# Attention on one core: scores given ahead of the turn, sums taken from the exponential, inverses spread by products

## What was changed

The low part of the query gets a stack of its own, copied by DMA into both halves, so that both score products go over 128 rows. The scores of tile n+2 stand ahead of the turn of tile n, a third buffer of probabilities is there, and VectorE adds the bias two tiles ahead. The exponential also gives each row's sum; VectorE inverts the 128x4 sums of a block; TensorE spreads them over the partitions by four products of a broadcast column with the identity, into the bank from which ScalarE has just copied the block's values. VectorE multiplies the two. The value table loses its columns of ones. The value weights of the sparse heads are loaded later, the sparse values are made in the banks of the turns, ahead of the turn of step 67, and the buffers of masks, slopes and the gate have moved; slopes of later heads are made from those two heads earlier.

```diff
@@ class Stacks @@
-        self.sets = [[core.view_r(6 + 16 * s + 4 * k, 1, L)[:, 0, :] for k in range(4)] for s in range(2)]
+        self.sets = [[core.view_r(6 + 24 * s + 4 * k, 1, L)[:, 0, :] for k in range(6)] for s in range(2)]
...
-        dst, src = (mixt.lo[:, p, :], mixt.raw[:, p, :]) if k else (mixt.hi[:, p, :], mixt.before[:, p, :])
-        nc.vector.tensor_tensor(dst, src, self.sets[p % 2][2 * k].bitcast(F32), ALU.subtract).then_inc(S["pair_lo"].sem, 1)
+        dst, src = (mixt.lo[:, p, :], mixt.raw[:, p, :]) if k else (self.sets[p % 2][2], mixt.before[:, p, :])
+        nc.vector.tensor_tensor(dst, src, self.sets[p % 2][4 * k].bitcast(F32), ALU.subtract).then_inc(S["pair_lo"].sem, 1)
...
-        q0, q1, k0, k1 = (part.bitcast(F32) for part in self.sets[p % 2])
+        q0, q1, l0, l1, k0, k1 = (part.bitcast(F32) for part in self.sets[p % 2])
...
+        sp.wait_ge(S["pair_lo"].sem, S["pair_lo"].at(2 * p + 1))
+        sp.dma_start(l1[64:P, :], l0[64:P, :]).then_inc(S["odd_copied"].sem, 16)
+        sp.dma_start(l1[0:64, :], l0[64:P, :]).then_inc(S["odd_copied"].sem, 16)
...
+        sp.dma_start(l0[64:P, :], l0[0:64, :]).then_inc(S["even_copied"].sem, 16)
...
-        rows, tile = slice(64 * e, 64 * e + 64), slice(i * P, (i + 1) * P)
-        q, k, low = self.sets[p % 2][e], self.sets[p % 2][2 + e], self.mixt.hi[:, p, :]
-        w = (i + 1) * P
+            pe.wait_ge(S["even_copied"].sem, S["even_copied"].at(48 * (p + 1)))
+        q, low, k = (self.sets[p % 2][2 * part + e] for part in range(3))
+        w, tile = (i + 1) * P, slice(i * P, (i + 1) * P)
         for a in range(0, w, BANK):
             b = min(a + BANK, w)
             out = self.core.psum[:, bank + a // BANK, 0:b - a]
             nc.tensor.matmul(out, q[:, tile], k[:, a:b], start=True, stop=False)
-            last = nc.tensor.matmul(out, low[rows, tile], k[rows, a:b], start=False, stop=True)
+            last = nc.tensor.matmul(out, low[:, tile], k[:, a:b], start=False, stop=True)
         return last
@@ phase_attention @@
-    probs = [core.view(178 + 4 * s, L) for s in range(2)]
-    biases = [core.view(186 + 4 * s, L) for s in range(2)]
-    turned = [core.view3(54, 4, BANK), core.view3(38, 8, BANK)]
-    halves = [core.view(64, L), core.view(CKVT_KB, L)]
-    masked = lambda n: core.view(158, BANK) if n in (FIRST + 1, FIRST + 3) else halves[n % 2]
-    inverse, mdist, gate = core.view(62, BANK), core.view(203.75, L), core.view(GA1_KB, D)
-    stat = core.tiny2[:, 0:16]
+    probs = [core.view(178 + 4 * s, L) for s in range(3)]
+    biases = [core.view(190, L), core.view(198, L)]
+    turned = [core.view3(150, 4, BANK), core.view3(54, 8, BANK)]
+    narrow, wide = [core.view(202.25, 384), core.view(158, BANK)], [core.view(198, L), core.view(CKVT_KB, L)]
+    masked = lambda n: (narrow if n < FIRST + 4 else wide)[n % 2]
+    mdist, gate = core.view(203.75, L), core.view(22, BANK)
+    slanted = [biases[0], mdist]
+    least, total, inverse = core.tiny2[:, 0:16], core.tiny2[:, 16:32], core.tiny2[:, 32:48]
...
-                    last = nc.tensor.transpose(ps[:, 4 + j // 4, (j % 4) * P:(j % 4 + 1) * P], probs[n % 2][:, j * P:(j + 1) * P], core.ident)
+                    last = nc.tensor.transpose(ps[:, 4 + j // 4, (j % 4) * P:(j % 4 + 1) * P], probs[n % 3][:, j * P:(j + 1) * P], core.ident)
...
-                column = 192 * (h % DENSE // 2) + 64 * (h % 2)
+                column = P * (h % DENSE // 2)
...
+            def sums(m):
+
+                pe.wait_ge(S["dve_free"].sem, S["dve_free"].at(m + 1))
+                pe.wait_ge(S["x_ready"].sem, S["x_ready"].at(m + 1))
+                for c in range(4):
+                    one = inverse[:, 4 * (m % 4) + c:4 * (m % 4) + c + 1].to_broadcast([P, P])
+                    last = nc.tensor.matmul(ps[:, 6 + m % 2, c * P:(c + 1) * P], one, core.ident, start=True, stop=True)
+                last.then_inc(S["col_ready"].sem, 1)
...
-                    nc.tensor.matmul(ps[:, 6 + t % 2, :], ckvt[:, t * P:(t + 1) * P], wuv, start=True, stop=True).then_inc(S["aux2_done"].sem, 1)
+                    nc.tensor.matmul(ps[:, 4 + t % 2, :], ckvt[:, t * P:(t + 1) * P], wuv, start=True, stop=True).then_inc(S["aux2_done"].sem, 1)
...
-            for n in range(N + 4):
+            for n in range(N + 8):
+                if n + 2 < N:
+                    scores(n + 2)
+                if n == FIRST + 3:
+                    values(2 * DENSE - 1, 3)
+                    sparse_values()
                 if n < N:
                     turns(n)
-                if n + 2 < N:
-                    scores(n + 2)
                 for m in range(blocks):
-                    if 1 <= n - ends[m] <= 4:
+                    if 1 <= n - ends[m] <= 4 and not (m == 2 * DENSE - 1 and n == FIRST + 3):
                         values(m, n - ends[m] - 1)
-                if n == FIRST + 3:
-                    sparse_values()
+                if n - 6 in ended:
+                    sums(ended[n - 6])
...
-                if n >= 2:
-
-                    dve.wait_ge(S["tr_done"].sem, S["tr_done"].at(n - 1))
+                if n >= 3:
+
+                    dve.wait_ge(S["tr_done"].sem, S["tr_done"].at(n - 2))
                 b = masked(n)[:, 0:w] if h >= DENSE else biases[h % 2][:, L - w:L]
 
-                nc.vector.tensor_tensor_reduce(out=probs[n % 2][:, 0:w], in0=pair(n, w), in1=b, scale=-SCALE, scalar=3.0e38,
-                                               op0=ALU.add, op1=ALU.min, accum_out=stat[:, n % 16:n % 16 + 1]).then_inc(S["dve_done"].sem, 1)
+                nc.vector.tensor_tensor_reduce(out=probs[n % 3][:, 0:w], in0=pair(n, w), in1=b, scale=-SCALE, scalar=3.0e38,
+                                               op0=ALU.add, op1=ALU.min, accum_out=least[:, n % 16:n % 16 + 1]).then_inc(S["dve_done"].sem, 1)
+
+            def inverted(m):
+                four = slice(4 * (m % 4), 4 * (m % 4) + 4)
+                dve.wait_ge(S["act_done"].sem, S["act_done"].at(ends[m] + 1))
+                if m >= 4:
+
+                    dve.wait_ge(S["col_ready"].sem, S["col_ready"].at(m - 3))
+                nc.vector.reciprocal(inverse[:, four], total[:, four]).then_inc(S["dve_free"].sem, 1)
 
             def divided(m):
                 h, b = m // 2, m % 2
-                rows, sums = slice(64 * (h % 2), 64 * (h % 2) + 64), slice(64 - 64 * (h % 2), P - 64 * (h % 2))
-                dve.wait_ge(S["aux_done"].sem, S["aux_done"].at(m + 1))
-                if m >= 1:
-
-                    dve.wait_ge(S["row_ready"].sem, S["row_ready"].at(m))
-                nc.vector.reciprocal(inverse[rows, :], ps[sums, 6 + m % 2, :]).then_inc(S["dve_chain"].sem, 1)
-                dve.wait_ge(S["dve_chain"].sem, S["dve_chain"].at(m + 1))
-                nc.vector.tensor_tensor(mixt.raw[rows, h // 2, b * BANK:(b + 1) * BANK], ps[rows, 6 + m % 2, :], inverse[rows, :], ALU.mult).then_inc(S["row_ready"].sem, 1)
+                rows, cols = slice(64 * (h % 2), 64 * (h % 2) + 64), slice(b * BANK, (b + 1) * BANK)
+                dve.wait_ge(S["col_ready"].sem, S["col_ready"].at(m + 1))
+                raw = mixt.raw[rows, h // 2, cols]
+                nc.vector.tensor_tensor(raw, ps[rows, 6 + m % 2, :], raw, ALU.mult).then_inc(S["row_ready"].sem, 1)
...
             biased(0)
-            for n in range(N + 6):
-                if n + 1 < N:
-                    biased(n + 1)
+            biased(1)
+            for n in range(N + 10):
+                if n + 2 < N:
+                    biased(n + 2)
                 if n < N:
                     h, i = steps[n]
                     if h % 2 == 0 and h // 2 + 1 < HEADS // 2 and i in (4, 5):
                         stacks.low(dve, h // 2 + 1, i - 4)
-                if n - 2 in finished_at and finished_at[n - 2] // 2 % 2 == 1:
-                    low(finished_at[n - 2])
-                if n in finished_at:
-                    divided(finished_at[n])
-                if n == N + 5:
-                    low(blocks - 1)
+                if n - 2 in ended:
+                    inverted(ended[n - 2])
+                if n - 7 in ended:
+                    divided(ended[n - 7])
+                if n - 9 in ended and ended[n - 9] // 2 % 2 == 1:
+                    low(ended[n - 9])
...
-                nc.scalar.activation(probs[n % 2][:, 0:w], probs[n % 2][:, 0:w], ACT.Exp, scale=-1.0, bias=stat[:, n % 16:n % 16 + 1]).then_inc(S["act_done"].sem, 1)
+                one = slice(n % 16, n % 16 + 1)
+                nc.scalar.activation(probs[n % 3][:, 0:w], probs[n % 3][:, 0:w], ACT.Exp, scale=-1.0, bias=least[:, one], accum_out=total[:, one]).then_inc(S["act_done"].sem, 1)
...
+            def kept_out(m):
+                h, b = m // 2, m % 2
+                rows, cols = slice(64 * (h % 2), 64 * (h % 2) + 64), slice(b * BANK, (b + 1) * BANK)
+                act.wait_ge(S["aux_done"].sem, S["aux_done"].at(m + 1))
```

(97 more changed lines are left out.)

3 lines of the change are left out of this document (1 added, 2 removed).

## The program it belongs to

```python
# dense head: a bias table holds log(multiplicity) - slope * distance
p = softmax(q @ k.T * 64**-0.5 + bias_h, axis=-1)      # 1024 x 1024, causal
out_h = p @ v_h                                        # 1024 x 64
# sparse head: latent queries and keys of rank 128, expanded values
score = sum_h w[t, h] * relu(q_idx[t, h] . k_idx[s])   # top 256 causal keys per row
p = softmax(q_lat @ c_kv.T * 64**-0.5 - slope * dist, only the selected keys)
out_h = (p @ c_kv) @ w_uv[h]
x = x + ga1 * (concat(out) @ w_out)
```

## Where the time went without the edit

| what | value |
|---|---|
| time, median of 3 runs | 3891.51 us (3889.76 to 3893.95) |
| profiled execution | 3891.9 us, span 3890.1 us |
| TensorE (PE) busy | 3525.0 us, 91% |
| VectorE (DVE) busy | 1913.2 us, 49% |
| ScalarE (ACT) busy | 1094.5 us, 28% |
| GpSimd (POOL) busy | 560.7 us, 14% |
| mean granted TensorE clock | 0.944 |
| first and last start of the line that adds the bias (L3292) | 2580.6 and 3002.8 us |

### One profiled run, no edit

One profiled execution on the slowest core, in us unless ns is written; L12 is line 12 of the kernel. 1 busy time (PEld: TensorE's weight loads), 2 busy tenths in 40 slices (PEclk: granted clock), 3 DMA queues, 4 the chain that ended last, 5 costly groups with the idle time before them and its releaser, 6 DMA issues. The chain is left out here.

```text
span 3890.1 us, 39586 instructions
## 1 busy us (share of the span) xinstructions
PE 3525.0 (91%) x15200; PEld 2739.0 (70%) x15200; DVE 1913.2 (49%) x2838; ACT 1094.5 (28%) x1710; POOL 560.7 (14%) x393
## 2 busy tenths in 40 slices
PE   7999788889788898999999998888889889999998
PEld 5776567657577586888888767755455768888886
DVE  4325444567441434555544549679666332424244
ACT  3222333233331222221112441134455221111112
POOL 0003364620100001100001200000045210000000
PEclk8999899889899999999999999988899989999999
DMA  3132332310231013322222202022111311111111
GB/s 115 71 101 83 112 116 76 119 62 1 95 87 60 12 49 108 109 92 97 93 86 76 76 11 60 30 58 54 41 25 28 119 38 44 54 43 54 43 54 54
DMA packets 221268, 263.18 MB, mean 68 GB/s; under 512 B 16827, under 2 KB 149844, under 8 KB 219074
## 3 DMA queue, kind: packets, MB, share of 16 engines
q1 hardware_dynamic: 221124, 261.22, 21.2%
HBM read 218.89 MB, written 29.18 MB: 64 GB/s over the span
## 5 line engine op out<-in xcount | busy, mean ns | idle before, releaser
L192 PE MATMUL psum<-rounded,rounded 128*128 128x512 f32 (+2 forms) x3936 | 1547.5, 393 | 181.3 <-POOL rounded L935 35.7
L193 PE MATMUL psum<-rounded,rounded 128*128 128x512 f32 (+2 forms) x3936 | 1537.3, 391 | 0.0
L194 PE MATMUL psum<-rounded,rounded 128*128 128x512 f32 (+2 forms) x3936 | 1536.3, 390 | 0.0
L192 PEld LDWEIGHTS psum<-rounded,rounded 128*128 128x128 f32 x3936 | 752.2, 191 | 359.3 <-POOL rounded L935 37.8
L194 PEld LDWEIGHTS psum<-rounded,rounded 128*128 128x128 f32 x3936 | 750.9, 191 | 153.2
L193 PEld LDWEIGHTS psum<-rounded,rounded 128*128 128x128 f32 x3936 | 752.1, 191 | 149.7 <-issue 0.2
L2714 DVE TENSOR_TENSOR plain<-psum,plain 128x512 f32<-128x512 f32 x432 | 288.6, 688 | 111.8 <-PE psum L194 110.1
L2725 DVE TENSOR_TENSOR plain<-psum,plain 128x512 f32<-128x512 f32 x44 | 30.4, 692 | 438.5 <-ACT plain L2634 438.5
L3091 DVE TENSOR_SCALAR_CACHE_REDUCE plain<-plain,plain 128x384 bf16<-128x384 f32 (+2 forms) x204 | 181.9, 942 | 1.3
L2706 DVE TENSOR_TENSOR rounded<-plain,rounded 128x512 fp32r<-128x512 f32 x108 | 96.4, 892 | 173.8 <-ACT rounded L2623 173.7
L3230 PE MATMUL psum<-plain,plain 128*128 128x512 f32 (+3 forms) x384 | 168.3, 551 | 0.9 <-ACT plain L3346 0.9
(11 more groups left out here) (299 smaller groups left out, 3595.0 us busy)
## 6 DMA issues: line engine op xcount, KB each, us to landing
plain<-in_ff_w_dram SPq DMA_DIRECT2D x64, 512.0 KB, 5.5
plain<-in_w_ada_dram SPq DMA_DIRECT2D x96, 256.0 KB, 3.3
plain<-in_w_gu_dram SPq DMA_DIRECT2D x44, 512.0 KB, 4.9
plain<-in_w_in_dram SPq DMA_DIRECT2D x36, 512.0 KB, 3.8
plain<-in_c_fwd_dram SPq DMA_DIRECT2D x64, 256.0 KB, 2.6
rounded<-rounded SPq DMA_DIRECT2D x48, 256.0 KB, 3.3
plain<-in_w_down_dram SPq DMA_DIRECT2D x22, 512.0 KB, 3.6
fold<-plain SPq DMA_DIRECT2D x8, 1024.0 KB, 4.7
```

Source lines behind the costliest of these rows:

```text
L192: nc.tensor.matmul(out, wh, xh, start=first, stop=False)
L193: nc.tensor.matmul(out, wh, xl, start=False, stop=False)
L194: return nc.tensor.matmul(out, wl, xh, start=False, stop=last)
```

## Measured

New time over old: 0.9768, so faster.

The changed kernel takes 3802.22 us (median of 4 runs, 3802.05 to 3805.19) against 3892.73 us before: a ratio of 0.9768, with an interval of 0.9751 to 0.9785.

A forecast was written before the change was run, and what follows sets the result against it. VectorE and TensorE were taken to set the pace by turns. Savings of 33 us in the first 4.6 heads, some 15 in the other 11.4 and perhaps 3 at the refill made 51 us: 3840 us, range 3813 to 3867.

The forecast's parts named there:

- the small terms: Gains forecast outside the first 4.6 heads: some 15 us over the other 11.4, perhaps 3 us at the sparse heads.
- the term without a price: Second score product over 128 rows: expected to change little, since its columns stay as many; no us were given.
- The stretch with the bisection: First 4.6 heads, about 160 us: VectorE loses nine reciprocals, 30 us, nearly all on the path; 33 us with TensorE's clock.
- In the other heads: Other 11.4 heads: idle time shrinks while products are added, 1.2 to 1.5 us gained each, some 15 us.
- 3 at the refill: Refill at the sparse heads: saves perhaps 3 us.
- The 4 us: TensorE's idle time per head in the other 11.4 heads, claimed to shrink from 4 us to 1.
- The second score product has as many columns as before: Score products in TensorE: with columns unchanged, going over 128 rows was claimed to change little; no us were given.
- The spread sums: TensorE's four added products per block, two blocks per head: about 1.7 us per head by spacing, at most 2.3.
- Giving scores first and a third buffer: Scores before the turns, plus another probability buffer: claimed to let a late VectorE be absorbed; no separate size.
- TensorE's clock recovers a little: First 4.6 heads, granted clock 0.84: a little recovery, counted with 30 us of reciprocals to make 33 us.

## Afterwards

### Why the prediction had the direction right and the size wrong

**The main cause.** The 32 reciprocals of 64x512 that left VectorE are the larger of the two causes of the 90.5 us. Put back alone, in the changed kernel, they made it 3889.3 us, 87 us slower; put back where the second score product went over 64 rows, they cost 60 us (3908.6 against 3848.5). They cost time in all heads, beside the bisection and behind it: put back alone, they lengthened the first five heads by 26 us and the ten behind them by 49.5 us. (Some 13 of the 87 us came behind the last turn, where the kernel before had not paid them.) Each took VectorE for 3.36 us and the product behind it for 0.69 us while a tile had 2.4 to 2.9 us (19.4 to 23.2 us per head of eight tiles); scores, exponential and turn of the next tiles stood behind it. TensorE then idled 85 us in fifteen heads, against 32 in the changed kernel, and its clock was 0.93 there, against 0.98. 26 of the 87 us came by way of ScalarE, which waited in order for the divided block (3862.9 us when that wait, and the subtraction behind it, came two tiles later). The rest is put down to VectorE's own time by what is left: in that run exponentials waited 95.5 us for its bias, against 29.6 in the changed kernel, and value products 21.8 us for the bank under division. The Trainium skill, page "TensorE: Matmul & The Clock Gate", section "Architectural detail: the array is 16× 32×32, not 1× 128×128", says that ScalarE and VectorE take their instructions strictly in order; the trace agrees, with 71.7 us in 16 waits of ScalarE for the divided block where the reciprocals were put back.

**The second cause, on top of it.** With VectorE out of the way TensorE's stream is the limit, and that stream was shortened by the second score product over 128 rows: with 64 rows put back alone the kernel took 3848.5 us, 46 us more. The two gains overlap: with the reciprocals standing, the 128 rows were worth 19 us.

**The step that failed.** The prediction put the 128 rows at next to nothing, and they were worth 46 us. With them taken back, the rest of the change gained 44 us (3892.7 to 3848.5), and 51 had been forecast for it. So the reciprocals and the small terms were priced about right in sum, and the term without a price was as large as the rest together.

**Point by point.**

- *The stretch with the bisection gives 33 us, since nine reciprocals leave a VectorE that is nearly full.* The first five heads lost 35 us, but that this fits is partly luck: 10 of the 35 are the 128 rows, and with 64 rows put back it was 25. The count was off too: the 163 us up to the end of the bisection hold 46 tiles, 5.75 heads, not 4.6.
- *In the other heads only 4 us of idle time each are to be had, 1.8 us of products are added, about 15 us in all, and 3 at the refill.* That makes 18 us; the ten heads behind the fifth gave 54. With 64 rows put back they gave 22, so the miss is in the rows. The 4 us were misread as well: they came of taking the spacing of TensorE's passes, about 19 us per head, as a floor. In the late head of 23.28 us TensorE was busy for 21.33 and idle for 1.95 (the 1.85 us that were read as idle belong to the loading of weights; the passes behind it idled 1.3 us). After the change that head took 19.43 us with 18.37 busy, the added products in it. What fell was above all the passes' own time, which had been held to be fixed.
- *The second score product has as many columns as before, so its 128 rows change little.* Wrong, as said: 46 us. Products of 512 columns stood 0.41 to 0.43 us apart before; 0.24 us of that was streaming and 0.19 us the load of weights, uncovered. In the late heads it is 22.8 us with 64 rows and 19.4 to 19.9 with 128, about 3 us per head.
- *The spread sums cost 1.7 us per head.* So the passes show: eight of 0.107 us per block, two blocks per head. No run took them out, so what they cost in the end is not shown. The sums in the exponential added 24.2 us to ScalarE and the copies of the blocks 18.8 us; both fitted in, as TensorE's waits in the turns for ScalarE's copies fell from 47.6 to 29.7 us.
- *Giving scores first and a third buffer let a late VectorE be absorbed.* Only in small part: with the scores behind the turn again the kernel took 3814.6 us, 12 us more, and with the reciprocals back two tiles of lead didn't absorb 4.1 us. The third buffer alone was not tried.
- *TensorE's clock recovers a little.* It did, from 0.84 to 0.97 beside the bisection and from 0.93 to 0.98 behind it. Before, for example, the passes stood still for 2.4 us ahead of 2710.6 us; from 2711 to 2724 us the granted clock was 0.50, the lower of the two levels (1.2 GHz, against 2.4), and a turn of eight blocks took 1.94 us, against 1.06 at full clock. The same 384 value passes were busy 168.3 us before (clock 0.89 over the fifteen heads), 164.9 with the reciprocals put back (0.93) and 149.6 after (0.98), so that 15 of these 19 us come back with the reciprocals.

With the reciprocals back and the second product over 64 rows the kernel was 17 us slower than before the change. That the spreading products eat there what order and buffer bring is only argued: no run took them out alone.

### What to carry to other kernels

Where two engines alternate, price each part of a change against the limit that the other parts leave: the same 128 rows were worth 19 us with VectorE late and 46 us without. A part that is put at nothing needs a reason: columns alone did not give the time of these products. Read the load of weights beside the product: where a load begins only with its own product, the spacing is columns plus load, not a floor. An instruction that is longer than a step was not absorbed here by two steps of lead; look too at which in-order engine has a consumer of it ahead of the next tile's work.

### What the runs showed of the hardware

TensorE loaded weights behind a running product where both had the same rows (128 behind 128, or, with both score products over the same 64 rows, 64 behind 64: products of 512 columns 0.23 us apart), and held the load back where the height changed (64 behind 128 or 128 behind 64: 0.40 to 0.44 us). With both over 64 rows the kernel took 3829.2 us, 19 us less than with the second alone over 64, though twice as many of its products have 64 rows. The load itself took 0.18 us for 64 rows and 0.19 us for 128. The Trainium skill, page "TensorE: Matmul & The Clock Gate", section "The mechanism", says that a load is pulled ahead of running products where its row group does not conflict with theirs or where it goes to the background weight buffer, and, under what overlaps, only where the row groups differ. Here loads into the same rows ran ahead, and those with another height, which shared 64 rows, did not; against the last of these the measurement decides. The same page, section "LDWEIGHTS (loading the stationary operand)", says that a load takes as long for few rows as for all; the trace agrees, with the 0.18 and 0.19 us.

A reciprocal of 64x512 took VectorE 3.36 us and a product of the same shape 0.69 us, nearly five times less; the reciprocal of 128x4 took 0.17 us.
